# Late rough scores over four heads, squares and logarithms reordered, four output transfers

## What was changed

In the own program ScalarE makes the eight high parts of x with two weight highs first and squares afterwards; VectorE adds the squares after the low parts; TensorE's sum of squares comes after the second unit. All logarithms read the sum in PSUM with scale 1/D and a bias of eps; VectorE's mean is made after them. SyncE loads the first queries first, and the second queries, keys and values ahead of the last key stores. The late rough scores stand at groups 2 and 4 of heads 0 to 3, not at groups 2 to 5 of heads 0 and 1. A logarithm of one column follows the last gelu. The output goes in four transfers on two queues.

```diff
--- before.py
+++ after.py
@@ -361,14 +361,16 @@
         for k in range(0, KD, 2):
             x_high(k)
             x_high(k + 1)
-            if k % 4 == 0:
-                high(k // 4)
+            if k == 0:
+                high(0)
+        high(1)
+        for k in range(KD):
             x_square(k)
-            x_square(k + 1)
-        for u in ARRIVE[2:4]:
-            high(u)
-        act.wait_ge(mean_done, 1)
-        nc.scalar.activation(inv, mean, ACT.Ln).then_inc(root_done, 1)
+            if k == KD // 2:
+                high(2)
+        high(3)
+        act.wait_ge(summed, 1)
+        nc.scalar.activation(inv, ps_sum[:, 0:WIN], ACT.Ln, scale=1.0 / D, bias=c["eps"][:]).then_inc(root_done, 1)
         act.wait_ge(root_done, 1)
         nc.scalar.activation(inv, inv, ACT.Exp, scale=-0.5).then_inc(root_done, 1)
         def place_keys():
@@ -390,6 +392,7 @@
                                      ACT.Copy).then_inc(v_placed, 1)
 
     def gpsimd(pool):
+        nc.gpsimd.memset(c["eps"][:], EPS)
         nc.gpsimd.memset(c["ones"][:], 1.0).then_inc(made, 1)
         pool.wait_ge(made, 1)
         nc.gpsimd.memset(win["k_l1"][HD:HD + 1].bitcast(F32), 1.0).then_inc(made, 1)
@@ -420,13 +423,11 @@
             x_low(k + 1)
             if k == 0:
                 unit_low(0)
-            if k == KD - 2:
-                unit_low(1)
-            if k:
-                add_square(k)
-            add_square(k + 1)
+        unit_low(1)
+        for k in range(1, KD):
+            add_square(k)
         unit_low(2)
-        dve.wait_ge(summed, 1)
+        dve.wait_ge(root_done, 1)
         nc.vector.tensor_scalar(mean, ps_sum[:, 0:WIN], 1.0 / D, EPS, ALU.mult, ALU.add).then_inc(mean_done, 1)
         unit_low(3)
         dve.wait_ge(root_done, 2)
@@ -492,10 +493,6 @@
             for k in range(KD):
                 if u == 0:
                     pe.wait_ge(x_lo_done, k + 1)
-                if u == 1 and k == 3:
-
-                    pe.wait_ge(gathered, KD - 1)
-                    nc.tensor.matmul(ps_sum[:, 0:WIN], c["ones"][:], all_squares, start=True, stop=True).then_inc(summed, 1)
                 if u < 2:
                     i = three_passes(nc, halves(ps[:, u % 3], BLK), wh[:, k], wl[:, k], both(x_hi, k), both(x_lo, k), k == 0, k == KD - 1)
                 else:
@@ -506,6 +503,9 @@
         pe.wait_ge(made, 1)
         for u in range(NU):
             unit(u)
+            if u == 1:
+                pe.wait_ge(gathered, KD - 1)
+                nc.tensor.matmul(ps_sum[:, 0:WIN], c["ones"][:], all_squares, start=True, stop=True).then_inc(summed, 1)
             if u == 2:
                 pe.wait_ge(table_in, 32)
                 nc.tensor.matmul(ps_dist[0:H, 0:DIST], table, hot, start=True, stop=True).then_inc(dist_done, 1)
@@ -580,7 +580,7 @@
         for n, (h, t) in enumerate((h, t) for h in range(H) for t in range(TB)):
             after = LATE if b == 1 else b + 1
             if after < NB:
-                STEPS[after * CHUNKS * QUARTERS + (2 if b == 1 else 1) + 2 * n].append(("X", h, BLOCKS[b] * TB + t))
+                STEPS[after * CHUNKS * QUARTERS + (2 if b == 1 else 1) + (2 * n if after < NB - 1 else 3 * n // 2)].append(("X", h, BLOCKS[b] * TB + t))
             elif h < H // 2:
                 STEPS[LAST + 1 - H + n].append(("X", h, BLOCKS[b] * TB + t))
     LATE_X = [(h, BLOCKS[-1] * TB + t) for h in range(H // 2, H) for t in range(TB)]
@@ -780,10 +780,8 @@
             for h in range(2, H):
                 if n == (FIRST_QUARTER + (h - 2) * HEAD_QUARTERS + AT["S"][-1]) // QUARTERS + 1:
                     load_head(h)
+        fox["second_loads"](sp)
         store_k(NB - 1, 1)
-        for i in range(2):
-            sp.wait_ge(k_out[i], 64 * NB)
-            sp.wait_ge(v_out[i], 32 * NB)
 
     def gpsimd(pool):
         own["gpsimd"](pool)
@@ -1313,7 +1311,7 @@
     FIRST, LAST = TB, TB - 1
     PER_HEAD = len(GROUPS)
     NG = H * PER_HEAD
-    LATE_AT = [(h, q) for h in range(2) for q in range(2, PER_HEAD)]
+    LATE_AT = [(h, q) for h in range(H // 2) for q in (2, 4)]
     assert len(LATE_AT) == kv["LATE_X"]
     r1 = Carve(R1)
     late_values, late_keys = r1.cut(NT, 4 * HD), r1.cut(S)
@@ -1387,26 +1385,27 @@
 
     def first_loads(sp):
 
+        kv["window_done"](sp)
+        load_queries(sp, 0, slice(0, 1), q_in[0])
         kv["values_done"](sp)
         kv["keys_stored"](sp, 0, NB - 1)
         load_keys(sp, 0, 0)
         kv["values_stored"](sp, NB - 1)
         kv["block_done"](sp, NB - 1)
         load_values(sp, 0, 0)
-        kv["window_done"](sp)
-        load_queries(sp, 0, slice(0, 1), q_in[0])
+
+    def second_loads(sp):
+
         load_queries(sp, 1, slice(0, 1), q_in[1])
+        kv["keys_stored"](sp, 0, NB)
+        load_keys(sp, 0, 1)
+        kv["values_stored"](sp, NB)
+        load_values(sp, 0, 1)
         load_keys(sp, 1, 0)
 
     def sync(sp):
-        for e in range(2):
-            kv["keys_stored"](sp, e, NB)
-        kv["values_stored"](sp, NB)
-        load_keys(sp, 0, 1)
-        load_values(sp, 0, 1)
         load_keys(sp, 1, 1)
-        kv["key_banks_read"](sp)
-        kv["value_banks_read"](sp)
+        kv["keys_stored"](sp, 1, NB)
         kv["block_done"](sp, NB)
         for odd in range(2):
             load_queries(sp, odd, slice(1, H // 2), q_in[2])
@@ -1620,7 +1619,7 @@
             if g >= LAG:
                 weigh(g - LAG)
 
-    return {"sync": sync, "gpsimd": gpsimd, "scalar": scalar, "vector": vector, "tensor": tensor, "first_loads": first_loads,
+    return {"sync": sync, "gpsimd": gpsimd, "scalar": scalar, "vector": vector, "tensor": tensor, "first_loads": first_loads, "second_loads": second_loads,
             "first_made": first_made, "first_tops": first_tops, "first_shift": first_shift,
             "keys_read": lambda engine, h: engine.wait_ge(scored, 2 * PER_HEAD * (h + 1)),
             "values_read": lambda engine, h: engine.wait_ge(weighted, PER_HEAD * (h + 1)),
@@ -1713,7 +1712,14 @@
         return ps_sum[:, 0:Q] if n == 3 else ps[:, n, 0:Q]
 
     OUT_BANKS = (3, 0, 1, 4, 2, 5, 3, 0)
+    own_cols = lambda tile: tile.rearrange("p k (c n) -> p k c n", c=PARTS_OF_OWN)[:, :, :, HALO:]
     out_bank = lambda j: (ps[:, OUT_BANKS[j]] if OUT_BANKS[j] < US else ps_y[:, OUT_BANKS[j] - US])[:, 0:Q]
+
+    def store(engine, i):
+
+        engine.wait_ge(y_added, i + 1)
+        engine.dma_start(dram["out"][:, 2 * i:2 * i + 2].rearrange("p k (c n) -> p k c n", c=PARTS_OF_OWN),
+                         own_cols(x1[:, 2 * i:2 * i + 2])).then_inc(stored, 16)
 
     def region_free(engine, n):
 
@@ -1784,12 +1790,9 @@
             sp.wait_ge(w_lo_done, n - RAWS + 1)
             source = {"out": dram["w_out"], "a": dram["w_a"], "g": dram["w_g"], "down": dram["w_down"]}[kind][j]
             sp.dma_start(raw[:, n % RAWS], source).then_inc(w_in[n % RAWS], 16)
-        for i in range(KD // 2):
-            sp.wait_ge(y_added, i + 1)
-            for e in range(PARTS_OF_OWN):
-                sp.dma_start(dram["out"][:, 2 * i:2 * i + 2, e * P:(e + 1) * P],
-                             x1[:, 2 * i:2 * i + 2, e * QC + HALO:(e + 1) * QC]).then_inc(stored, 16)
-        sp.wait_ge(stored, 16 * KD)
+        for i in range(0, KD // 2, 2):
+            store(sp, i)
+        sp.wait_ge(stored, 16 * KD // 2)
 
     def gpsimd(pool):
         fox["values_read"](pool, H - 1)
@@ -1800,8 +1803,8 @@
 
         def root(i):
             n = OWN if i == 2 else Q
-            act.wait_ge(mean_done, i + 1)
-            nc.scalar.activation(inv[:, i, 0:n], mean[:, i, 0:n], ACT.Ln).then_inc(root_done, 1)
+            act.wait_ge(*((y_summed, 1) if i == 2 else (summed, i + 1)))
+            nc.scalar.activation(inv[:, i, 0:n], ps_sum[:, 0:n], ACT.Ln, scale=1.0 / D, bias=c["eps"][:]).then_inc(root_done, 1)
             act.wait_ge(root_done, 2 * i + 1)
             nc.scalar.activation(inv[:, i, 0:n], inv[:, i, 0:n], ACT.Exp, scale=-0.5).then_inc(root_done, 1)
 
@@ -1862,6 +1865,8 @@
                 tap(i, 0)
             if i:
                 gelu(i - 1)
+            if i == NF:
+                nc.scalar.activation(part[:, 0:1], c["ones"][:, 0:1], ACT.Ln)
             highs(min(ahead(i) + 2, NU))
             if i < NF:
                 tap(i, 1)
@@ -1879,6 +1884,8 @@
             nc.scalar.activation(mix[:, j, 0:OWN], ps_y[:, j // 2, j % 2 * OWN:(j % 2 + 1) * OWN], ACT.Copy,
                                  scale=c["gains"][:, 3 * KD + j:3 * KD + j + 1]).then_inc(y_copied, 1)
         root(2)
+        for i in range(1, KD // 2, 2):
+            store(act, i)
 
     def vector(dve):
         done = PARTS
@@ -1909,9 +1916,10 @@
 
         def rms(i):
             n = OWN if i == 2 else Q
-            nc.vector.tensor_scalar(mean[:, i, 0:n], ps_sum[:, 0:n], 1.0 / D, EPS, ALU.mult, ALU.add).then_inc(mean_done, 1)
             if i == 0:
                 lows(KD + PARTS - 1)
+            dve.wait_ge(root_done, 2 * i + 1)
```

(3 more changed lines are left out.)

## The computation

```python
def rmsnorm(x, g):
    inv = lax.rsqrt(jnp.mean(x * x, axis=-1, keepdims=True) + EPS)
    return x * inv * g

h = rmsnorm(x, pre_attn_g)                      # x: 2048 x 1024
qa, ka, va, qb, kb, vb, f_logit = split(h @ w_in)
out_a = swa_sink_mixer(qa, ka, va, swa_sinks, rel_bias_table)   # 8 heads, 2 KV heads, window of 128
log_f = log_sigmoid(f_logit + fox_forget_b)
# fox_mixer, 8 heads of 64: F = cumsum(log_f)
s = qb @ kb.T * d ** -0.5 + (F[t] - F[s])       # keys s <= t
out_b = softmax(s) @ vb
x = x + rmsnorm(concat(out_a, out_b) @ w_out, post_attn_g)
h = rmsnorm(x, pre_ffn_g)
u = h @ w_up                                    # 1024 -> 2 * 2816
c = conv_b + sum(up[:, i:i + S] * conv_w[i] for i in range(3))
a, g = c[..., :2816], c[..., 2816:]
x = x + rmsnorm((gelu(a) * g) @ w_down, post_ffn_g)
```

## The kernel as it stood

| quantity | value |
| --- | --- |
| median of two runs | 665.48 us |
| the profiled execution, its own time | 662.94 us |
| its span on the slowest core (core 7) | 661.4 us |
| spans of the eight cores | 649.9 to 661.4 us |
| TensorE matmul busy | 608.3 us (92%) |
| VectorE busy | 442.4 us (67%) |
| ScalarE busy | 298.3 us (45%) |
| mean granted TensorE clock, core 7 | 0.973 |

### Its profile

One profiled execution on the slowest core, in us unless ns is written; L12 is line 12 of the kernel. 1 busy time (PEld: TensorE's weight loads), 2 busy tenths in 40 slices (PEclk: granted clock), 3 DMA queues, 4 the chain that ended last, 5 costly groups with the idle time before them and its releaser, 6 DMA issues.

```text
span 661.4 us, 15242 instructions; the slowest of 8 cores (649.9 to 661.4 us)
## 1 busy us (share of the span) xinstructions
PE 608.3 (92%) x4858; PEld 593.3 (90%) x4858; DVE 442.4 (67%) x867; ACT 298.3 (45%) x552; POOL 45.1 (7%) x114
## 2 busy tenths in 40 slices
PE   0998899999999999996879999998999999999991
PEld 0798899999999999996879999998999999999990
DVE  1887356545656658656456888558798777777754
ACT  3773033224241332212335777374676555665533
POOL 1000201101112100013000000000000000000000
PEclk9999899999999999997689999999999999999997
DMA  7979554665555542249799572272367555555302
GB/s 187 305 204 208 145 185 128 177 156 183 154 152 152 153 129 65 65 116 242 191 268 300 154 264 65 74 224 80 110 193 236 173 175 185 188 186 177 118 1 64
DMA packets 64277, 108.01 MB, mean 163 GB/s; under 512 B 5928, under 2 KB 44744, under 8 KB 62664
## 3 DMA queue, kind: packets, MB, share of 16 engines
q1 hardware_dynamic: 63624, 105.99, 54.7%
q10 hardware_dynamic: 576, 1.05, 0.8%
HBM read 86.67 MB, written 20.35 MB: 162 GB/s over the span
## 4 chain that ended last, share of the span: by engine, by line
PE 77%; DVE 5%; SPq 5%; DMA 5%; issue 4%; ACT 4%; DVEq 0%; ACTq 0%
PE kv_v L1145 13%; PE mlp_units L151 5%; PE mlp_units L150 5%; PE mlp_units L149 5%; PE kv_k L149 4%; PE mlp_y L150 4%; PE kv_k L150 4%; PE kv_k L151 4%; PE mlp_y L149 4%; PE mlp_y L151 4%; PE fox_o L149 2%; PE fox_o L150 2%; PE fox_o L151 2%; DMA q_parts<-own_out_hl 2%; DMA all_raw<-w_own 2%
## 5 line engine op out<-in xcount | busy, mean ns | idle before, releaser
L1145 PE MATMUL kv_v<-all_parts,attention_x_parts 128*128 128x256 f32 (+1 forms) x768 | 106.5, 289 | 4.0 <-DVE all_parts L460 2.0
L1145 PEld LDWEIGHTS kv_v<-all_parts,attention_x_parts 128*128 128x128 f32 x768 | 97.8, 191 | 4.7 <-issue 4.4
L1814 ACT ACTIVATE all_parts<-all_raw 128x1024 fp32r<-128x1024 f32 x56 | 59.3, 1062 | 36.1 <-PE mlp_units L151 17.6
L149 PE MATMUL kv_k<-attention_x_parts,all_parts 128*128 128x256 f32 x256 | 75.1, 293 | 0.0
L150 PE MATMUL kv_k<-attention_x_parts,all_parts 128*128 128x256 f32 x256 | 71.8, 280 | 0.0
L151 PE MATMUL kv_k<-attention_x_parts,all_parts 128*128 128x256 f32 x256 | 71.8, 280 | 0.0
L1461 ACT ACTIVATE fox_prob<-fox_scores,attention_negF 128x260 f32<-128x260 f32 (+1 forms) x128 | 48.5, 422 | 48.0 <-PE fox_scores L1589 44.4
L1890 DVE TENSOR_TENSOR all_parts<-all_raw,all_parts 128x1024 fp32r<-128x1024 f32 x56 | 68.3, 1219 | 0.8 <-ACT all_parts L1814 0.6
L1085 DVE SCALAR_TENSOR_TENSOR attention_fox_top<-kv_steps,kv_negF,attention_fox_top 128x260 f32<-128x260 f32 (+1 forms) x112 | 45.0, 406 | 24.6 <-PE kv_steps L1243 20.4
L149 PE MATMUL mlp_units<-mlp_h_hi,all_parts 128*128 128x260 f32 x192 | 54.2, 282 | 0.9 <-DVE mlp_h_lo L1924 0.9
L151 PE MATMUL mlp_units<-mlp_h_hi,all_parts 128*128 128x260 f32 x192 | 54.3, 283 | 0.0
(11 more groups left out here) (289 smaller groups left out, 1727.2 us busy)
## 6 DMA issues: line engine op xcount, KB each, us to landing
all_raw<-w_a SPq DMA_DIRECT2D x22, 512.0 KB, 4.8
all_raw<-w_g SPq DMA_DIRECT2D x22, 512.0 KB, 4.7
all_raw<-w_down SPq DMA_DIRECT2D x22, 512.0 KB, 3.8
v_parts<-all_first_parts SPq DMA_DIRECT2D x32, 256.0 KB, 2.6
all_parts<-k_parts SPq DMA_DIRECT2D x8, 896.0 KB, 7.1
all_raw<-xT SPq DMA_DIRECT2D x6, 1024.0 KB, 6.8
all_raw<-x_rows SPq DMA_DIRECT2D x6, 1024.0 KB, 6.7
all_raw<-w_own SPq DMA_DIRECT2D x8, 512.0 KB, 11.8
```

What stands on the lines that cost most here:

```text
L149: nc.tensor.matmul(out, w_hi, x_hi, start=start, stop=False)
L1145: i = nc.tensor.matmul(ps_v[:, e, 0:cols.stop - cols.start], x[:, b % 2, k, t * P:(t + 1) * P], w[:, k, cols], start=first, stop=last)
L1814: nc.scalar.activation(w_hi[n % PARTS], raw[:, n % RAWS], ACT.Copy).then_inc(w_hi_done, 1)
```

## Forecast, written ahead of the run

TensorE was taken to bound the kernel, so only its gaps and the chain after its last matmul count. Terms: -5.5 - 1.8 + 1.0 = -6.3, from 665.5 to 659.2 us; predicted 659.5, range 653.5 to 665.5.

## Timing with the edit

Run time went down by 0.52%.

Over 31 runs of the changed kernel and 30 of the kernel before, the medians are 658.79 and 661.86 us, and the ratio is 0.9948 (95% interval 0.9933 to 0.9962): a gain of 0.52%, or 3.4 us. The median of 665.48 us shown above came from two of those runs. Runs in which one die was disturbed are in the medians and not in the ratio.

What follows compares the result with a forecast made beforehand.

Steps and rivals of the forecast that it cites:

- the hand-over to the forgetting attention: Near 300 us: earlier queries and spread late rough scores shorten TensorE's waits, against later key stores; 5.5 us gained.
- the end: Last 15 us: table load hidden behind the last gelu and four stores on two queues; gain 1.8 us.
- the start: First 40 us: earlier high parts give about 0.5 us, the later sum of squares costs about 1.5; net cost 1.
- two late rough scores a head instead of four: Hand-over: should free about 4 of the 6.2 us TensorE waits in three late rough scores for VectorE's reads.
- the low clock as a danger: Hand-over: TensorE's clock falls for longer if later key stores hold VectorE's low parts; part of the 669 us case.
- the queries, loaded ahead of the values: Hand-over, SyncE's queue: moved ahead of the value loads, they should free most of TensorE's 4.1 us wait.
- the last key stores, some 2 us later: Hand-over: issued at 309.33 us before, they now stand behind the second loads, and VectorE's third low part waits for them.
- counter-case: Hand-over: later key stores hold VectorE's low parts and the score banks, the clock falls longer; 5 us lost, 669 us.
- the place of the sum on TensorE: Start: sum of squares after the second unit, about 3 us later; first scaling slips 2.3; cost about 1.5 us.
- the table load moved ahead: End: the 1.28 us load between last scaling and logarithm is hidden when loaded behind the last gelu.
- four stores on two queues instead of eight on one: End: eight stores hold the queue for 4.50 us; with four on two queues the last pair becomes one, about 0.5 us.
- the queue: Hand-over, SyncE's order: queries first free most of 4.1 us, against last key stores some 2 us later.

## Review

### Why the prediction came near in time and missed in its parts

The forecast was 659.5 us, from -5.5 at the hand-over to the forgetting attention, -1.8 at the end and +1.0 at the start, a gain of 6.3 us on 665.5. Measured are 658.8 us and, against the kernel before, a gain of 3.4 us (ratio 0.9948, 0.9933 to 0.9962). The time came nearer than the gain because the kernel before takes 661.9 us in the median of 30 runs, 3.6 less than the median of two that the forecast started from; the range of 653.5 to 665.5 would have held no gain at all too. The main cause of the gain is the spreading of the late rough scores over four heads: alone it makes the kernel faster by 1.08% (0.9864 to 0.9920), some 7.1 us. On the same chip the forgetting stage takes 126.1 us with the scores spread and 134.4 without. Two other parts of the change take most of that back: the new order of SyncE's queue, without which the changed kernel is 3.2 us faster (ratio 0.9900 instead of 0.9948), and the new start, without which it is 3.0 us faster (0.9904). With the end's 2.3 us (ratio 0.9966 alone) the sum is -7.1 + 3.2 + 3.0 - 2.3 = -3.2 us, against -3.4 measured; each term is uncertain by one to two us, as three of them were measured on another chip, so the agreement is closer than it had to be.

Point by point:

- Forecast: two late rough scores a head instead of four (rough scores of the last keys, taken during the first heads, each behind VectorE's read of the one before) free about 4 of the 6.2 us that TensorE waits there. The mechanism was right, the size was half. With the scores spread alone all 6.2 us of waiting went, though other waits of some 2 us took part of their place, and with it came clock: before, on core 7, TensorE ran at a granted clock of 0.50 from 319 to 329 us, behind a gap of 2.1 us, and issued 48 matmuls; with the scores spread alone it ran at 1.00 and issued 88. Over the eight cores the lower clock cost 7.2 us around the hand-over without the spreading and 1.9 with it, on one chip. The prediction had the low clock as a danger and not as a gain. The Trainium skill, in TensorE: Matmul & The Clock Gate, Part 1: The HAM clock gate, says that the default is the lower level, that activity lifts it, and that idle time brings it back; the trace agrees, with 0.50 behind the gap and 1.00 where it is gone.
- Forecast: the queries, loaded ahead of the values, free most of the 4.1 us that TensorE waits for them, and the last key stores, some 2 us later behind the second loads, cost less than that. This step failed, in sign. The queries did come in time, and the wait for them is gone on all cores. But TensorE then waits 3.6 us on every core for the first work of VectorE and ScalarE on the scores, since the queries were not the only thing that came late: against the changed kernel with only the old queue order put back, the first score comes 3.3 us sooner and the first exponential only 1.1. The last key stores do leave some 2 us later (317.2 us instead of 314.9, medians of the eight cores in the same comparison); the prediction took 309.33 us for their issue, which is the first half's, and the last pair of before leaves at 312.15 on core 7. What it had too small is what hangs on them. Behind the second loads these stores also take longer to land (5.7 us instead of 3.8), so that they land 4.2 us later, and VectorE's third low part, which waits for their landing, starts within 0.1 us of it in both kernels: nothing there was spare. VectorE waits 6.2 to 10.3 us (0 to 2.9 before the change), TensorE behind it 3.1 to 6.1 us, and on core 7 the clock fell to 0.53 and 0.66 around 320 us. Alone on the kernel before, the new order makes it 0.70% slower. The prediction's own counter-case named this chain and gave it too little weight.
- Simply moving the key stores back ahead of the second loads does not help either (ratio 0.9964): VectorE's wait goes, but the 3.6 us behind the earlier scores stay, and TensorE waits 1.2 to 5.2 us for keys instead. So the loss belongs to the order as a whole. Why those key loads then take so long (8.7 us to landing in the median of core 4's small ones, from 300 to 340 us, with the DMA engines 99% busy) was not taken apart, nor whether the queries alone, ahead of the values, would gain anything.
- Forecast: the start costs 1 us, as the sum of squares comes about 3 us later. The direction was right, the size 3.0 us. The sum of squares came 4.1 us later after the first matmul (15.0 against 10.9), not 3. The first scaling came 4.5 us later after the first matmul (21.2 against 16.7), not 2.3. The prediction priced only the place of the sum on TensorE and had no term for the squares gathered behind the high parts. Before, they filled the time in which ScalarE waits for x; now ScalarE stands 1.14 and 2.88 us for x, and the squares then alternate with VectorE's sums, through two buffers. TensorE waits 1.0 us for the sums and 2.0 us for the first scaling. The traces show 5 us lost up to the first window score on one chip and 3 to 4 us on the others; 3.0 us remain in the time. Which of the moves in the start costs how much was not run apart.
- Forecast: the end gains 1.8 us, 1.28 from the table load moved ahead and about 0.5 from four stores on two queues instead of eight on one. It did, by other parts: 1.7 us lie between the last matmul and the first sum into x (9.2 to 7.5), the table load's 1.28 and some 0.4 that the prediction did not have. They are not the mean's, which was done 0.1 us before the load began and so cost nothing; most of them is an idle time of VectorE ahead of the last refining operation, 0.46 us before and 0.1 after, whose cause stays open. The half microsecond for the stores is not there: a store of 256 KB lands 2.9 to 3.2 us after its issue, one of 128 KB after 1.9, and from the first sum into x to the end it takes 7.1 us before and after (6.9 with the end changed alone). By the Trainium skill, ScalarE: Activation LUTs, What ACT_TABLE_LOAD costs, a switch is a load of about 1283 ns and a drain of about 1380 ns. The load took 1.28 us here; no row of this tail shows the drain, as the load began 0.01 us after the last scaling's end and the logarithm followed in 0.02. On the second queue, the Trainium skill, DMA: Bandwidth & Descriptors, Issuing engines are not separate DMA queues, says that it saves only the time of issuing, which is usually small; the measured 0 to 0.2 us agree.
- The rough scores of the next-to-last block stand at closer steps too, which the prediction had no term for: TensorE's wait of 1.1 us on the last of them is gone on every core. That part was not run alone.

That the total fell inside the range is thus partly luck: a gain undersized by 3 us, two terms that came out worse by 5 (the queue, counted as a gain of about 1.5) and 2 (the start), and a starting point 3.6 us too high.

### What to carry to other kernels

Before two loads change places in a queue that issues in order, list what now stands behind them and who waits for that: a store that frees a buffer can be more urgent than the load that shows up as the longest wait. And ask what would be waited for next if that load came at once; here it was 3.6 us of the 4.1. A chain in which TensorE waits for VectorE to read its last small result is worth spreading out even where each wait is 2 us, since the clock lost behind such gaps can double the price. Work that an engine does while it would otherwise wait for data is cheap where it stands, and may not be where it is gathered behind.

### What the runs showed of the hardware

- A gap can cost twice: from 319 to 329 us, behind a gap of 2.1 us, TensorE was busy throughout at a granted clock of 0.50 and did 48 matmuls, where it does 88 at 1.00. Not every gap does: one of 2.0 us at 335 us on the same core left the clock at 1.00 for the 6 us behind it.
- A store's landing depends on what stands ahead of it in the queue: the last key stores, of 128 KB each, took 5.7 us to land behind the second loads, 3.8 in the old order and, on another chip, 2.7 where they came first (medians of the eight cores).
- A store of 256 KB on either queue lands 1.0 to 1.3 us later than one of 128 KB (2.9 and 3.2 against 1.9), and four large stores on two queues ended at most 0.2 us sooner than eight small ones on one.
- One chip granted 0.81 to 0.84 in the MLP, where the others granted 1.00: from the sum of the output norm to the last down-projection matmul it took about 218 us there and 199.8 on the others, and the kernel before 681.9 against 660.4 us. In the dense stretch from 100 to 250 us the same chip granted 1.00.
